# Delta stage: a tile's outputs copied by ScalarE at its first visit, added by VectorE at its second only

## The chip, the cores and the metric

The kernel runs on one core of a Trainium2 chip. The metric is the device time of one execution in microseconds (us); the median of three executions of the kernel before is 2783.21 us (2782.81 to 2783.5). The core has a matrix engine (TensorE, PE in the profile; its weight loads are listed apart as PEld), a vector engine (VectorE, DVE), an activation engine (ScalarE, ACT), GpSimd (POOL) and a queue of transfers (SyncE, SP). Each runs its own list of instructions in order, and they wait for each other through semaphores.

## The reference

One layer of an encoder: a normalised input is projected once; a short convolution and a bidirectional gated DeltaNet mix the tokens; an output projection, a router and a mixture of experts follow. The change lies in the DeltaNet scan. For each direction and each of 4 heads, with a state `S` (128 x 128):

```
def step(s, xs):
    qd, kd, wn, un, qkn, gl = xs
    v_new = un - jnp.einsum('bhid,bhde->bhie', wn, s)
    o = jnp.einsum('bhid,bhde->bhie', qd, s) + jnp.einsum('bhij,bhje->bhie', qkn, v_new)
    s = s * jnp.exp(gl)[..., None, None] + jnp.einsum('bhid,bhie->bhde', kd, v_new)
    return s, o
...
o_f = chunk_gated_delta(q, k, v, g_f, beta_f)
o_b = rev(chunk_gated_delta(rev(q), rev(k), rev(v), rev(g_b), rev(beta_b)))
o = o_f + o_b
```

There are 2048 tokens of a prompt and 256 of a sample, each a sequence of its own. What matters here is the last line: a token's output is the sum of what the forward scan and the backward scan give.

## The kernel before

The kernel is a row of stages (normalise, project, decays, delta, output, route, experts, finish), each of which ends before the next begins. The function `delta` works on 18 tiles of 128 tokens: 16 of the prompt, 2 of the sample. It has two lanes, `d` = 0 for the forward and `d` = 1 for the backward direction, which run side by side; names of buffers and semaphores carry the lane's number. At visit `c` lane 0 is at tile `c` and lane 1 at tile `15 - c` (in the prompt), or lane 0 at 16, 17 and lane 1 at 17, 16 (in the sample).

Every engine runs the same loop (`run`): in step `a` it prepares tile `a` (inverse of the triangular matrix by blocks, in `A`, a pair of PSUM buffers per lane, named delta_prep in the profile) and scans tile `c = a - 1` (in `B`, the PSUM pair named delta_scan). The order in a step is the order of the code; nothing schedules it. After step 17 comes one with `a` = None, which scans the last tile.

What a step does, in the names that the change and the prediction touch:

- TensorE (`step`, with `scan`, `turn_keys`, `queries`): local matrices of the next tile (L1088), at the end of a step; then, in the next step, the keys turned (L1050), `scan` part 0 (keys times state, L1038, delta_keT), the queries (L1038, out of delta_qkv, which wait for `kdec_set`, since they overwrite the buffer that the turned keys stood in), part 1 (L1038, delta_R times delta_rv, which waits for `rv_set` and for `R_copied`), part 2 (delta_qdT), the inverse in three levels (L1045) with parts 3 and 4 of the scan between them, and `join` (L1111, L1113). Part 4 finishes a tile's output in `B[0]` and raises `o_ready`.
- VectorE: `solve` (L1238 to L1245, a chain of 15 small operations that waits for L1088 through `local_ready`), `residual` (L1181, delta_rv), then its share of the inverse, `decayed`, `advance`, `block_sums` (L1222, L1227, which release L1088), and at the end of the step `emit` (L1198) for both lanes: `O[tile] = B[0] + O[tile]`, out of PSUM and SBUF into SBUF. `emit` raises `o_added`, for which part 0 of the next scan of the same lane waits, as it overwrites `B[0]`.
- ScalarE: `kdec` (L1002, which raises `kdec_set`), `eg`, the decays, the new values (L991, delta_vn), its share of the inverse (L1014), the next values (L985), the far half of R (L1022) and the corners of R (L1025, which raise `R_copied`); after these `kdec` of the next step.
- GpSimd: the masks (L939, L912, L919) and the keys and queries grown by their decay (L928, L929).

The whole of `O` (18 tiles of 128 x 512) is zeroed by GpSimd in the stage before (L751), so `emit` can add at both visits.

Of the kernel before, what the change touches and what calls it, by code (L numbers as in the profile page):

```python
# [26 lines left out]
ACT = mybir.ActivationFunctionType  # L27
# [5 lines left out]
NT = T // P  # L33
# [3 lines left out]
HEADS = 4  # L37
# [775 lines left out]
def delta(nc, k, gates, gc_rows, feat, O):  # L813
# [12 lines left out]
    with ExitStack() as ctx:  # L826
        b = Bufs(nc, ctx, "delta_")
        L = []
        for d in range(2):
            v = {n: b.sb(f"{n}{d}", [P, HEADS, P]) for n in "masked eg near rv vn S".split()}  # L830
# [17 lines left out]
        E = [{n: b.sem(f"{n}{d}") for n in sems} for d in range(2)]  # L848
# [12 lines left out]
        def tile(d, s):  # L861

            if isinstance(s, int) and s >= LT_TILES:
                return s if d == 0 else NT - 1 - (s - LT_TILES)
            return s if d == 0 else s * -1 + (LT_TILES - 1)

        def run(eng, step):

            for a in range(NT):
                step(a, a - 1 if a else None, a % 2)  # L870
            step(None, NT - 1, 0)

        def more(a):
            return not isinstance(a, int) or a + 1 < NT

        def second(a):
            return not isinstance(a, int) or a >= 2

        def state(c):

            return c + 2 if isinstance(c, int) and c >= LT_TILES else c + 1

        @block.sync
        def _(sp):
            def step(a, c, r):
                if a is None:
                    return
                for d, v, e in lanes:

                    if second(a):  # L890
                        sp.wait_ge(e["masked"], a - 1)
                        sp.wait_ge(e["eg_set"], a - 1)
                    sp.dma_start(v["row"][r][:, :, :].rearrange("p h c -> p (h c)"),
                                 gc_rows[d, bass.ds(tile(d, a), 1), :].rearrange("a n -> (a n)").partition_broadcast(P)).then_inc(e[f"row_loaded{r}"], 16)
                for d, v, e in lanes:

                    if second(a):
                        sp.wait_ge(e["qdT_set"], a - 1)
                        sp.wait_ge(e["qk"], a - 1)
                    sp.dma_start(v["in"][r][:, :, :], feat[0:3 * HEADS, :, bass.ds(tile(d, a) * P, P)]  # L900
                                 .rearrange("c p t -> p c t")).then_inc(e[f"loaded{r}"], 16)

            run(sp, step)

        @block.gpsimd
        def _(pool):
# [41 lines left out]
            mask_row(0, 0)  # L948
            nearest(0, 0)
            run(pool, step)  # L950

        @block.scalar
        def _(act):
            def take_gates(a):
                for d, v, e in lanes:

                    if a >= 3:
                        act.wait_ge(e["kdec_set"], a - 2)
                        act.wait_ge(e["S_set"], state(a - 3) + 1)
                    act.activation(v["gs"][a % 3][:, :], gates[:, d, bass.ds(tile(d, a), 1), :].rearrange("p a c -> p (a c)"), ACT.Copy).then_inc(e["gates_set"], 1)  # L960

            def grow(a, r):
                for d, v, e in lanes:
                    act.wait_ge(e[f"row_loaded{r}"], (a - r) * 8 + 16)
                    wait_if_any(act, e["qdT_set"], a)
                    act.activation(v["eg"][:, :, :], v["row"][r][:, :, :], ACT.Exp).then_inc(e["eg_set"], 1)

            def decay(d, a, r):
                v, e = L[d], E[d]
                act.wait_ge(e["gates_set"], a + 1)  # L970
                act.wait_ge(e["masked"], a + 1)
                if second(a):
                    act.wait_ge(e["lt_set"], a - 1)
                    act.wait_ge(e["qkT_set"], a - 1)
                for h in range(HEADS):
                    m = act.activation(v["dec"][r][:, h, :], v["masked"][:, h, :], ACT.Exp, bias=v["gs"][a % 3][:, h:h + 1])
                m.then_inc(e["dec_set"], 1)

            def values(a, c, r):
                for d, v, e in lanes:  # L980
                    act.wait_ge(e["vturned"], a + 1)

                    if second(a):
                        act.wait_ge(e["rv_set"], c)
                    act.activation(v["vtok"][r][:, :, :], v["B"][1][:, :, :], ACT.Copy).then_inc(e["vtok_set"], 1)  # L985

            def new_values(c):
                for d, v, e in lanes:
                    act.wait_ge(e["Tv_ready"], c + 1)
                    wait_if_any(act, e["o_ready"], c)  # L990
                    act.activation(v["vn"][:, :, :], v["B"][1][:, :, :], ACT.Copy).then_inc(e["vn_set"], 1)  # L991

            def step(a, c, r):
                if a is None:
                    new_values(c)
                    return
                for d, v, e in lanes:
                    act.wait_ge(e["kturned"], a + 1)
                    if second(a):
                        act.wait_ge(e["kv_ready"], c)  # L1000
                    for h in range(HEADS):
                        m = act.activation(v["kdec"][r][:, h, :], v["A"][1][:, h], ACT.Copy, scale=v["gs"][a % 3][:, 4 + h:5 + h])  # L1002
                    m.then_inc(e["kdec_set"], 1)
                grow(a, r)
                if more(a):
                    take_gates(a + 1)
                    decay(0, a + 1, 1 - r)
                if c is not None:
                    new_values(c)
                for l in range(NL):  # L1010
                    for d, v, e in lanes:
                        act.wait_ge(e["X_ready"], a * NL + (l + 1))
                        late = HALF[d][1] if l == NM else slice(0, P)
                        act.activation(v["Xc"][late, :, :], v["A"][1][late, :, 0:64], ACT.Copy).then_inc(e["X_set"], 1)  # L1014
                    if l == 0 and more(a):
                        decay(1, a + 1, 1 - r)
                if more(a):
                    values(a + 1, a, 1 - r)
                for d, v, e in lanes:
                    early, late = HALF[d]  # L1020
                    act.wait_ge(e["dR_ready"], a * NL + NL)
                    act.activation(v["R"][r][early, :, late], v["A"][1][early, :, 64:P], ACT.Copy, scale=-1.0).then_inc(e["far_set"], 1)  # L1022
                for d, v, e in lanes:
                    for q in CORNERS:
                        m = act.activation(v["R"][r][q, :, q], v["Rc"][q, :, :], ACT.Copy)  # L1025
                    m.then_inc(e["R_copied"], 1)

            take_gates(0)
            for d in range(2):
                decay(d, 0, 0)  # L1030
            values(0, None, 0)
            run(act, step)

        @block.tensor
# [141 lines left out]
        def _(dve):  # L1176
# [15 lines left out]
            def emit(d, c):  # L1192

                v, e = L[d], E[d]
                dve.wait_ge(e["o_ready"], c + 1)
                wait_if_any(dve, E[1 - d]["o_added"], c)
                out = O[:, bass.ds(tile(d, c), 1), :].rearrange("p a (h c) -> p (a h) c", h=HEADS)
                dve.tensor_tensor(out, v["B"][0][:, :, :], out, ALU.add).then_inc(e["o_added"], 1)  # L1198

# [58 lines left out]
            def step(a, c, r):  # L1258
                if a is None:
                    residual(c, 1 - r)  # L1260
                    for d in range(2):
                        advance(d, c)
                        emit(d, c)
                    return
# [28 lines left out]
                if c is not None:  # L1293
                    for d in range(2):
                        emit(d, c)
# [33 lines left out]
def wait_if_any(eng, sem, value):  # L1329

    if not isinstance(value, int) or value > 0:
        eng.wait_ge(sem, value)
# [904 lines left out]
```

## Time and profile before

| what | value |
|---|---|
| median of 3 executions | 2783.21 us |
| the profiled execution, its own time | 2783.14 us |
| its span in the trace | 2781.4 us |
| 440 us of the delta stage (940 to 1380 us): PE, DVE, ACT, POOL busy | 410.3, 332.1, 219.0, 281.8 us |
| the additions of L1198 | 36, 678 ns each |
| a step of the loop, from one L1088 to the next | 26.03 us |
| TensorE clock granted in that stretch | 1.00 |

The delta stage takes some 494 us of the span, from 884.6 to 1378.6 us. In it each engine's instructions recur from step to step. A row of the timeline gives the start in us, the time until the last instruction of the row ended, the engine, the line, the operation, output and inputs, how many instructions it merges, and in brackets how long the engine had been idle before and what released it. Ends of matrix products are modelled; the starts of their weight loads (PEld) are the firmer mark.

### The profile page before, as it was taken

To read this page: it belongs to the slowest core of one execution; us is meant where nothing else is said; L and a number is where in the kernel's file an instruction comes from. 1 tells how busy PE (TensorE), PEld (TensorE's weight loads), DVE (VectorE), ACT (ScalarE), POOL (GpSimd) and SP (SyncE) were. 2 spreads that over 40 slices of the span, in tenths; PEclk is the share of its full clock that TensorE was granted. 3 is DMA by queue.
4 is the path that set the end of the run, shared out by engine and by line. 5 is a ranking of instruction groups with operands and counts; after the bars stand their busy time and mean duration, and the time that the engine had idled before them with its cause. 6 is when DMAs were issued, how large, how long until landed. Compare 5 with 4: busy or idle time off the path is not lost. (4 is left out here: it accounts for less than half of the span.)

```text
span 2781.4 us, 48440 instructions
## 1 busy us (share of the span) xinstructions
PE 2505.7 (90%) x16673; PEld 2204.2 (79%) x16674; DVE 1779.7 (64%) x2170; ACT 1037.5 (37%) x2282; POOL 1230.4 (44%) x913
## 2 busy tenths in 40 slices
PE   5999999999995999999799984988999999999990
PEld 4999999999993888888678863776887888878870
DVE  7366566565562777777533338699668666687773
ACT  6155164262362555455332222322323333233324
POOL 3222122212212766666322212566557655676660
PEclk9999999999997999999999986999999999999995
DMA  4012112111112222222154443796678777877777
GB/s 163 20 59 70 33 45 68 40 44 58 49 45 76 86 87 75 88 86 74 56 168 147 143 150 142 246 372 221 191 223 293 230 223 219 298 253 241 247 258 287
DMA packets 223053, 408.38 MB, mean 147 GB/s; under 512 B 14408, under 2 KB 103736, under 8 KB 222904
## 3 DMA queue, kind: packets, MB, share of 16 engines
q1 hardware_dynamic: 207624, 350.91, 36.0%
q0 software_dynamic: 15296, 55.59, 8.4%
q8 instruction: 97, 1.59, 0.2%
q14 instruction: 36, 0.29, 0.0%
HBM read 326.01 MB, written 80.44 MB: 146 GB/s over the span
## 5 line engine op out<-in xcount | busy, mean ns | idle before, releaser
L508 PE MATMUL project_proj<-hT_high,project_w_high 128*128 128x412 f32 (+3 forms) x1392 | 474.8, 341 | 28.0 <-POOL project_w_low L465 18.4
L508 PE MATMUL project_proj<-hT_high,project_w_low 128*128 128x412 f32 (+3 forms) x1392 | 474.2, 341 | 0.0
L508 PE MATMUL project_proj<-hT_low,project_w_high 128*128 128x412 f32 (+3 forms) x1392 | 474.1, 341 | 0.0
L1982 PE MATMUL experts_h<-experts_w_high,experts_xT_high 128*128 x832 | 338.6, 407 | 19.5 <-DVE experts_w_low L1882 11.7
L1882 DVE TENSOR_TENSOR experts_w_low<-experts_w_whole,experts_w_high 128x2048 fp32r<-128x2048 f32 x128 | 337.8, 2639 | 4.4
L1982 PE MATMUL experts_h<-experts_w_low,experts_xT_high 128*128 x832 | 334.1, 402 | 0.0
L1982 PE MATMUL experts_h<-experts_w_high,experts_xT_low 128*128 x832 | 329.0, 395 | 0.0
L470 POOL TENSOR_TENSOR project_squares_low<-project_squares_whole,project_squares_high 128x410 fp32r<-128x410 f32 (+1 forms) x72 | 75.7, 1051 | 538.8 <-ACT project_squares_high L608 538.7
L508 PEld LDWEIGHTS project_proj<-hT_high,project_w_high 128*128 128x128 f32 (+1 forms) x1392 | 260.8, 187 | 34.9 <-POOL project_w_low L465 19.8
L1880 DVE CAST experts_w_high<-experts_w_whole 128x2048 fp32r<-128x2048 f32 x128 | 195.4, 1527 | 114.5 <-DMA experts_w_whole<-in_w_dram 114.2
L508 PEld LDWEIGHTS project_proj<-hT_high,project_w_low 128*128 128x128 f32 (+1 forms) x1392 | 260.6, 187 | 5.0 <-issue 0.9
L508 PEld LDWEIGHTS project_proj<-hT_low,project_w_high 128*128 128x128 f32 (+1 forms) x1392 | 260.6, 187 | 4.8 <-issue 0.7
L1982 PEld LDWEIGHTS experts_h<-experts_w_high,experts_xT_high 128*128 128x128 f32 x832 | 158.0, 190 | 60.3 <-issue 21.6
L696 DVE RECIPROCAL lg<-lg 128x410 f32<-128x410 f32 (+2 forms) x72 | 183.7, 2551 | 33.2 <-ACT lg L616 31.0
L1982 PEld LDWEIGHTS experts_h<-experts_w_high,experts_xT_low 128*128 128x128 f32 x832 | 158.2, 190 | 39.6
L1982 PEld LDWEIGHTS experts_h<-experts_w_low,experts_xT_high 128*128 128x128 f32 x832 | 158.4, 190 | 33.7
L2003 PE MATMUL experts_ye<-experts_w_high,experts_gT_high 128*128 128x512 f32 x416 | 169.6, 408 | 15.7 <-POOL experts_gT_low L1941 10.3
L1930 POOL DMA_INDIRECT x_rows<-experts_yout,idx x52 | 116.7, 2244 | 129.9 <-ACT experts_yout L2060 126.4
L2003 PE MATMUL experts_ye<-experts_w_low,experts_gT_high 128*128 x416 | 166.7, 401 | 0.0
L1895 DVE CAST experts_w_high<-experts_w_whole 128x2048 fp32r<-128x2048 f32 x64 | 87.0, 1359 | 123.4 <-PE experts_ye L2003 123.4
L2060 ACT ACTIVATE experts_yout<-experts_ye,slot_gate 128x512 f32<-128x512 f32 x104 | 70.7, 689 | 254.4 <-POOL experts_silu L1952 131.9
L939 POOL TENSOR_TENSOR delta_M<-delta_lt,lvl 128x512 f32<-128x512 f32 x108 | 137.2, 1303 | 63.2 <-PE delta_prep L1111 63.2
(306 smaller groups left out, 5254.3 us busy)
## 6 DMA issues: line engine op xcount, KB each, us to landing
experts_w_whole<-in_w_dram SPq DMA_DIRECT2D x128, 1024.0 KB, 9.0
experts_w_whole<-in_w_dram SPq DMA_DIRECT2D x32, 2048.0 KB, 15.2
delta_qkv<-feat SPq DMA_DIRECT2D x36, 768.0 KB, 4.6
project_w_whole<-in_w_tiles_dram SPq DMA_DIRECT2D x28, 512.0 KB, 3.9
feat<-project_out SPq DMA_DIRECT2D x48, 205.0 KB, 2.0
x_rows<-output_x SPq DMA_DIRECT2D x19, 512.0 KB, 6.5
xn_rows<-output_xn SPq DMA_DIRECT2D x19, 512.0 KB, 6.6
normalise_x<-in_x_dram SPq DMA_DIRECT2D x18, 512.0 KB, 3.5
```

Of the source, the lines that this page charges most:

```text
L470: pool.tensor_tensor(sq_low[:, 0:cols], sq[:, 0:cols], sq_high[:, 0:cols].bitcast(F32), ALU.subtract).then_inc(sq_split, 1)
L508: r = pe.matmul(dst, w[s][:, kt, 0:m], x[:, kt, lo:hi], start=kt == 0 and i == 0, stop=kt == KD - 1 and i == 2)
L696: dve.reciprocal(r, r).then_inc(inverted, 1)
L939: pool.tensor_tensor(v["M"][:, l], v["lt"][r][:, :, :], bcast(k["lvl"][:, d, l, :], HEADS, 1), ALU.mult).then_inc(e["M_set"], 1)
L1880: dve.tensor_copy(high, loaded).then_inc(e["w_high_set"], 1)
L1882: m = dve.tensor_tensor(low, loaded, high.bitcast(F32), ALU.subtract)
L1895: dve.tensor_copy(w2_high[:, :, cols], w2_whole[:, p, :, cols]).then_inc(e["w2_high_set"], 1)
L1930: pool.indirect_dma_start(out=x2_rows[:, :], out_offset=bass.IndirectOffsetOnAxis(ap=y_ix, axis=0), in_=yo[:, :], in_offset=None, compute_ ...
L1982: m = pe.matmul(out[:, :], x[p][:, kt, :], w, start=kt == 0 and i == 0, stop=kt == KD - 1 and i == 2)
L2003: m = pe.matmul(Y[n][:, :], g[:, c, :], w, start=c == 0 and i == 0, stop=c == FF // P - 1 and i == 2)
L2060: m = act.activation(yo[:, c * 512:(c + 1) * 512], Y[c][:, :], ACT.Copy, scale=y_gate[q])
```

## The change

At a tile's first visit (by either lane) ScalarE copies `B[0]` to `O`; at its second visit VectorE adds, as before. A new helper says which visit it is:

```
+        def visited(d, c):
+            other = next(n for n in range(NT) if tile(1 - d, n) == tile(d, c))
+            return (other, 1 - d) < (c, d)
...
+            def emit_first(d, c):
+                v, e = L[d], E[d]
+                if visited(d, c):
+                    return
+                act.wait_ge(e["o_ready"], c + 1)
+                out = O[:, bass.ds(tile(d, c), 1), :].rearrange("p a (h c) -> p (a h) c", h=HEADS)
+                act.activation(out, v["B"][0][:, :, :], ACT.Copy).then_inc(e["o_added"], 1)
...
             def step(a, c, r):
                 if a is None:
                     new_values(c)
+                    for d in range(2):
+                        emit_first(d, c)
                     return
...
                     act.activation(v["R"][r][early, :, late], v["A"][1][early, :, 64:P], ACT.Copy, scale=-1.0).then_inc(e["far_set"], 1)
+                if c is not None:
+                    for d in range(2):
+                        emit_first(d, c)
                 for d, v, e in lanes:
                     for q in CORNERS:
...
             def emit(d, c):
                 v, e = L[d], E[d]
+                if not visited(d, c):
+                    return
                 dve.wait_ge(e["o_ready"], c + 1)
-                wait_if_any(dve, E[1 - d]["o_added"], c)
+                dve.wait_ge(e["o_added"], c)
+                dve.wait_ge(E[1 - d]["o_added"], c)
```

First visits are `c` = 0 to 7 and 16, in both lanes: 18 copies. Second visits are `c` = 8 to 15 and 17: 18 additions. `O` is still zeroed in the stage before.

ScalarE from the end of step 1 into step 2, before (`O` is the output buffer, `delta_R`, `delta_kdec` and `delta_eg` as above; the digit behind a name is the lane, then the buffer):

```order
L985 ACTIVATE delta_vtok1_0<-delta_scan11 128x512
L1022 ACTIVATE delta_R0_1<-delta_prep01 64x4x64
L1022 ACTIVATE delta_R1_1<-delta_prep11 64x4x64
L1025 ACTIVATE delta_R0_1<-delta_Rc0 64x4x64 x2
L1025 ACTIVATE delta_R1_1<-delta_Rc1 64x4x64 x2
L1002 ACTIVATE delta_kdec0_0<-delta_prep01,delta_gs0_2 128x128 x4
```

The same place after the change, where the lines have higher numbers:

```order
L999 ACTIVATE delta_vtok1_0<-delta_scan11 128x512
L1038 ACTIVATE delta_R0_1<-delta_prep01 64x4x64
L1038 ACTIVATE delta_R1_1<-delta_prep11 64x4x64
L991 ACTIVATE O<-delta_scan00 128x512
L991 ACTIVATE O<-delta_scan10 128x512
L1044 ACTIVATE delta_R0_1<-delta_Rc0 64x4x64 x2
L1044 ACTIVATE delta_R1_1<-delta_Rc1 64x4x64 x2
L1018 ACTIVATE delta_kdec0_0<-delta_prep01,delta_gs0_2 128x128 x4
```

Two copies now stand between the far half and the corners of R, ahead of `kdec` of the next step. The same pair stands there in steps 1 to 8 and in step 17.

VectorE at the same turn of the steps, before (`delta_spread` is what L1088 multiplies, `delta_X8` the small solution):

```order
L1222 TENSOR_REDUCE delta_blk1<-delta_near1 128x4x8
L1227 TENSOR_TENSOR delta_spread<-delta_blk1,unit8 128x256
L1198 TENSOR_TENSOR O<-delta_scan00,O 128x512
L1198 TENSOR_TENSOR O<-delta_scan10,O 128x512
L1238 TENSOR_TENSOR delta_prep10<-delta_prep00,delta_X8 128x8x7
```

and after:

```order
L1244 TENSOR_REDUCE delta_blk1<-delta_near1 128x4x8
L1249 TENSOR_TENSOR delta_spread<-delta_blk1,unit8 128x256
L1260 TENSOR_TENSOR delta_prep10<-delta_prep00,delta_X8 128x8x7
L1263 TENSOR_TENSOR delta_X8<-unit8,delta_prep10 128x8x7
```

The two additions are gone there; in steps 9 to 16 and in the last one they stand where they stood. TensorE, GpSimd and the queue have the same instructions in the same order.

## Rows read from the trace of the kernel before

**Rows 1.** Waits in 940 to 1380 us: who waited for whom, total us, times, longest.

```profile
DVE delta_Rc L1282 <- PE delta_prep L1045: 83.6, 50, 3.4
PE delta_prep L1088 <- issue: 20.1, 16, 1.3
```

**Rows 2.** Timeline, VectorE, turn from step 4 to step 5.

```profile
1028.14 1.50 DVE L1227 TENSOR_TENSOR delta_spread<-delta_blk,unit 128x256 f32<-128x256 f32 x1
1029.56 1.28 DVE L1198 TENSOR_TENSOR O<-delta_scan,O 128x512 f32<-128x512 f32 x2
1030.88 0.22 DVE L1238 TENSOR_TENSOR delta_prep<-delta_prep,delta_X 128x56 f32<-128x56 f32 x1
...
1034.34 1.29 DVE L1181 TENSOR_TENSOR delta_rv<-delta_vtok,delta_scan 128x512 f32<-128x512 f32 x2
```

**Rows 3.** Timeline, TensorE and its weight loads, the same turn.

```profile
1029.74 1.10 PE L1088 MATMUL delta_prep<-delta_spread,block 128*128 128x512 f32 x2 [1.25 <-issue]
...
1030.67 1.04 PE L1050 MATMUL delta_prep<-ident,delta_qkv 128*128 128x128 f32 x8
...
1031.44 1.86 PEld L1038 LDWEIGHTS delta_scan<-delta_S,delta_keT 128*128 128x128 f32 x16
...
1033.23 1.87 PEld L1038 LDWEIGHTS delta_prep<-delta_qkv 128*128 128x128 f32 x16
...
1035.10 1.86 PEld L1038 LDWEIGHTS delta_scan<-delta_rv,delta_R 128*128 128x128 f32 x16
```

**Rows 4.** Timeline, ScalarE, the same turn.

```profile
1027.46 1.06 ACT L985 ACTIVATE delta_vtok<-delta_scan 128x512 f32<-128x512 f32 x2
1028.52 0.78 ACT L1022 ACTIVATE delta_R<-delta_prep 64x256 f32<-64x256 f32 x2
1029.32 1.71 ACT L1025 ACTIVATE delta_R<-delta_Rc 64x256 f32<-64x256 f32 x4
1031.31 2.17 ACT L1002 ACTIVATE delta_kdec<-delta_prep,delta_gs 128x128 f32<-128x128 f32 x8 [0.28 <-PE delta_prep L1050]
```

**Rows 5.** Timeline, turn from step 0 to 1, where no addition stands.

```profile
926.36 1.04 PE L1050 MATMUL delta_prep<-ident,delta_qkv 128*128 128x128 f32 x8
...
926.56 0.22 DVE L1238 TENSOR_TENSOR delta_prep<-delta_prep,delta_X 128x56 f32<-128x56 f32 x1 [2.62 <-PE delta_prep L1088]
...
927.85 2.17 ACT L1002 ACTIVATE delta_kdec<-delta_prep,delta_gs 128x128 f32<-128x128 f32 x8
...
929.04 2.00 PEld L1038 LDWEIGHTS delta_prep<-delta_qkv 128*128 128x128 f32 x16
...
930.02 1.29 DVE L1181 TENSOR_TENSOR delta_rv<-delta_vtok,delta_scan 128x512 f32<-128x512 f32 x2
...
930.96 1.87 PEld L1038 LDWEIGHTS delta_scan<-delta_rv,delta_R 128*128 128x128 f32 x16
```

**Rows 6.** Timeline, ScalarE, two copies out of PSUM in step 1.

```profile
932.37 1.28 ACT L991 ACTIVATE delta_vn<-delta_scan 128x512 f32<-128x512 f32 x2
```

**Rows 7.** Timeline, step 17, whose solve starts later than in other steps.

```profile
1347.68 1.28 DVE L1181 TENSOR_TENSOR delta_rv<-delta_vtok,delta_scan 128x512 f32<-128x512 f32 x2
...
1348.44 1.86 PEld L1038 LDWEIGHTS delta_scan<-delta_rv,delta_R 128*128 128x128 f32 x16 [0.93 <-issue]
```

**Rows 8.** Timeline, turn from step 17 to the last scan.

```profile
1365.23 1.28 DVE L1198 TENSOR_TENSOR O<-delta_scan,O 128x512 f32<-128x512 f32 x2
...
1366.52 1.86 PEld L1038 LDWEIGHTS delta_scan<-delta_S,delta_keT 128*128 128x128 f32 x16
...
1366.59 0.78 ACT L1022 ACTIVATE delta_R<-delta_prep 64x256 f32<-64x256 f32 x2 [0.83 <-PE delta_prep L1113]
1367.39 1.71 ACT L1025 ACTIVATE delta_R<-delta_Rc 64x256 f32<-64x256 f32 x4
1367.79 0.69 DVE L1181 TENSOR_TENSOR delta_rv<-delta_vtok,delta_scan 128x512 f32<-128x512 f32 x1 [1.28 <-PE delta_scan L1038]
1368.53 1.86 PEld L1038 LDWEIGHTS delta_scan<-delta_rv,delta_R 128*128 128x128 f32 x16
```

## The prediction

> **What bounds the kernel now.** I read the waits of the delta stage first. The one engine that others wait for is TensorE, and VectorE's largest idle time is behind its products of the inverse. TensorE itself has one regular gap, 1.3 us ahead of L1088, once in each of the 16 turns of the loop [rows 1]. I then read the timeline around one turn (step 4 to 5), an engine at a time, since the change touches just that place, and asked of each start which event came last.
>
> L1088 starts at 1029.74, behind `delta_spread` (VectorE, 1028.14 + 1.50 = 1029.64). So the gap is VectorE's last block sums, which stand ahead of the additions in VectorE's order, and not the additions [rows 2, 3]. From L1088 on TensorE works without a gap. The additions run from 1029.56 to 1030.84, and the solve (L1238) starts at 1030.88, which looks as if it had waited for them. But it also starts 0.21 us behind the first turned keys (1030.67) [rows 2, 3], and at the turn from step 0 to 1, where no addition stands and VectorE had been idle for 2.62 us waiting for L1088, the same distance is 926.56 - 926.36 = 0.20 us [rows 5]. So TensorE's L1088 and the additions end together, within 0.01 us. This is the reading on which most hangs.
>
> Next, what sets part 1 of the scan (the load at 1035.10)? Three things could: TensorE's own pace, the residual, or `kdec` through the queries.
> - Pace: 16 loads took 1033.23 - 1031.44 = 1.79 us, so the next 16 would be through at 1035.02 [rows 3].
> - Residual: where it is surely last, part 1 follows its start by 1348.44 - 1347.68 = 0.76 us [rows 7]. 1034.34 + 0.76 = 1035.10, which is the start seen [rows 2, 3]. So the residual sets it, by 0.08 us.
> - `kdec`: in step 1 the queries follow its start by 929.04 - 927.85 = 1.19 us and part 1 by 930.96 - 927.85 = 3.11 us; the residual would have allowed 930.02 + 0.76 = 930.78, so there it was `kdec` [rows 5]. At the turn I look at it starts at 1031.31 [rows 4] and would allow 1034.42. It has 0.68 us of room.
>
> **The change part by part.** *VectorE loses 18 additions.* In steps 1 to 8 a pair of 1.28 us goes [rows 2]. The solve can't start earlier, since L1088 ends no earlier: worth 0.01 us a step, taken as 0. What hid the additions is TensorE's L1088, 1.10 us plus its signal. The pair of step 17 (1365.23 to 1366.51) stands ahead of the residual, which waits for TensorE until 1367.79 anyway [rows 8]: 0.
>
> *ScalarE gains 18 copies, PSUM to SBUF, 128 x 512.* No such copy into `O` is in the trace; the same form and size is L985, a pair of which holds the engine for 1.06 us, from 1027.46 to the start of the next at 1028.52 [rows 4]. The other pair of this form, L991, took 1.28 us in one piece [rows 6]. From below, the pair of half the size (L1022) takes 0.78 us [rows 4]. I take 1.06. The wait that comes with each copy, for `o_ready`, has ended by then: TensorE does part 4 of the scan before `join`, and L1022 already needed the end of `join`. Behind the pair are queued the corners of R, `kdec`, `eg`, the gates and a decay. The corners start at 1029.32 + 1.06 = 1030.38, end 1.71 us later at 1032.09, and `kdec` starts at 1032.11, with the 0.02 us that lie between L1022's end and L1025 now [rows 4]. It was at 1031.31, so it is 0.80 us late against 0.68 us of room. Part 1 comes at 1032.11 + 3.11 = 1035.22 instead of 1035.10: 0.12 us. TensorE is what everybody follows from there until L1088, so nothing gives this back in the step, and ScalarE meets TensorE again at `join`, so nothing is carried on either. Eight turns (into steps 2 to 9): 8 x 0.12 = 1.0 us. With 0.78 us for the pair `kdec` comes at 1031.83, which allows 1034.94: 0. With 1.28 us it is 8 x 0.34 = 2.7 us. The rest of what is queued there is waited for much later: new values are wanted by part 3 of the scan, behind level 1 of the inverse.
>
> The Trainium skill ("ScalarE: Activation LUTs", the section on what a table load costs) gives an ACTIVATE with immediate scale and bias 186 ns + 0.833 ns an element, and an overlap of about 93 ns between neighbours; an estimate from it is 613 ns for one copy and 1.13 us for a pair, against 1.06 us in the trace. By the page the sum would be 8 x 0.07 = 0.6 us higher. [...] What speaks against the move is where the copies queue.
>
> *The last turn, step 17 into the last scan.* `O` of visit 16 is a first visit, so ScalarE copies it, and it can do so only behind L1022, which is released by `join` at its very end. Part 0 of the last scan overwrites `B[0]` and waits for `o_added`. Before, that was the pair at 1365.23, done before TensorE was through with `join`, and part 0 started at 1366.52 [rows 8]. Now the first copy starts at 1367.39, where the corners start now, ends 0.58 us later (half a pair is 0.53 to 0.64), and the load follows a signal by 0.10 us (1.19 less half of `kdec`'s 2.17 [rows 5]), at 1368.07. That is 1.5 us later than 1366.52. What follows is serial: residual, part 1, new values, parts 3 and 4, end of the stage. The residual's first half ends at 1367.79 + 1.5 + 0.69 = 1369.98, and the first corners at 1367.39 + 1.06 + half of 1.71 = 1369.3, so the corners aren't last. Cost 1.5 us, from 1.3 (half of 0.78) to 1.6 (half of 1.28). In the loop the same wait is free: copies would end at 1029.32 + 1.06 = 1030.38, part 0 starts at 1031.44 [rows 3, 4].
>
> *VectorE's remaining 18 additions* have one more wait each, raised a step earlier. No row prices a wait that is already met; the gap between the pair's end and L1238 is 0.04 us [rows 2], so at most 8 x 0.05 = 0.4 us in steps 9 to 16, taken as 0.
>
> Sum: 1.0 + 1.5 = 2.5 us, on the profiled execution's own 2783.14 us: 2785.6. The median shown is 0.07 us above that execution, so 2785.7. Ends of the unknown costs: 0 + 1.3 = 1.3 us (2784.5) and 2.7 + 1.6 + 0.4 = 4.7 us (2787.9).
>
> **Rivals.**
> 1. *The loop pays nothing.* ScalarE overlaps the copies with what stands around them, or the room is a little larger than 0.68 us. For it: `kdec` exceeds its room by only 0.12 us, and no copy into `O` is in the trace. Against: step 1 shows the distance of 3.11 us directly. Time: 2783.2 + 1.5 = 2784.7.
> 2. *The solve does start earlier.* If the additions' end, and not L1088, released L1238, the residual would come earlier, but part 1 then runs into TensorE's pace at 1035.02, 0.08 us earlier, in eight turns 0.6 us, and `kdec` would have to be out of the way too. Time: 2783.2 - 0.6 + 1.5 = 2784.1. Against it stand the 0.20 us of step 1. To be measurably faster each of eight steps would need 0.7 us, and TensorE has no gap that the additions cause.
> 3. *Slower, measurably.* The copies into `O` hold ScalarE much longer than those into delta_vtok, because VectorE and GpSimd work next to them. With e for a pair, the cost is 8 x (e - 0.94) + e/2 + 0.97, which passes 5.6 us at e = 1.43. At 1.6 us a pair it would be 5.3 + 1.8 = 7.1 us: 2790.3. Against: both pairs of this form in the trace are at or below 1.28 us.
> 4. *The change doesn't do what it says.* The instruction order shows 18 copies and 18 additions, so this is out.
>
> **How the numbers follow.** A measurement here can tell 0.2% (5.6 us) from no change. Forecast 0.78; rival 1 0.10; rival 2 0.04; rival 3 0.04; 0.04 for something I haven't seen, half of it on each side. The first three all lie within 0.2% of before, and so does a part of the rest. Faster 0.02, no change 0.93, slower 0.05. Range: the bounds give 2784.5 to 2787.9; rival 2 takes the lower end to 2783.6, and a little is added on both sides for what the other stages vary by: 2783.3 to 2788.5.
>
> **What would show it.** L1238 still about 0.2 us behind the first turned keys in steps 2 to 9, VectorE idle ahead of it for about 1.3 us behind L1088. `kdec` at those turns without idle time ahead of it, some 0.8 us later against L1088. The period from one L1088 to the next 26.15 us for the early steps and 26.03 us for the later. The load of part 0 of the last scan behind a wait for ScalarE of 1.5 us. I would be wrong if the early period fell below 26.03 us (then VectorE's additions did bind something), or if it rose by 0.5 us or more (then the copies are dearer or `kdec` has less room).

## The result, and the profile after

| | before | changed |
|---|---|---|
| median of 19 executions each | 2783.21 us (2779.9 to 2786.5) | 2787.73 us (2785.3 to 2790.4) |
| ratio to before, 95% interval | | 1.0018 (1.0011 to 1.0025) |
| span of the profiled execution | 2781.4 us | 2785.2 us |
| the stretch from step 2's L1088 to the first ScalarE instruction of the output stage | 427.00 us | 430.42 us |
| of it the eight turns from step 2 to step 10 | 208.26 us | 208.52 us |
| of it the seven turns from step 10 to step 17 | 182.24 us | 182.42 us |
| of it step 17, the last scan and the way into the output stage ("last turn") | 36.50 us | 39.48 us |

The changed kernel is slower by 4.5 us between the medians (3 to 7 us by the interval). 2787.7 us lies in the range given (2783.3 to 2788.5), 2 us above the forecast, and 0.18% is just within the 0.2% that was called no change, though the interval reaches beyond it. The lower rows are taken from starts of TensorE's weight loads of L1088 (L1107 after the change) in the timeline. The turns repeat from execution to execution within a few hundredths of a us, while whole executions of one kernel lie 5 to 7 us apart, so these rows show what the device times can't. Of each kernel they come from one profiled execution. Of the 3.4 us in the stretch 3.0 are in the last turn.

The timeline of the changed kernel, turn from step 3 to 4, the place of [rows 2 to 4]; L1107 is L1088 of before, L1044 the corners of R, L1018 `kdec`, L1200 the residual, L1260 the solve, L1057 the scan and the queries:

```profile
1003.96 1.08 ACT L991 ACTIVATE O<-delta_scan 128x512 f32<-128x512 f32 x2
1004.39 1.10 PE L1107 MATMUL delta_prep<-delta_spread,block 128*128 128x512 f32 x2 [1.26 <-issue]
1004.93 1.70 ACT L1044 ACTIVATE delta_R<-delta_Rc 64x256 f32<-64x256 f32 x4
1005.32 1.04 PE L1069 MATMUL delta_prep<-ident,delta_qkv 128*128 128x128 f32 x8
1005.52 0.23 DVE L1260 TENSOR_TENSOR delta_prep<-delta_prep,delta_X 128x56 f32<-128x56 f32 x1 [1.24 <-PE delta_prep L1107]
1006.65 2.17 ACT L1018 ACTIVATE delta_kdec<-delta_prep,delta_gs 128x128 f32<-128x128 f32 x8
1007.87 1.97 PEld L1057 LDWEIGHTS delta_prep<-delta_qkv 128*128 128x128 f32 x16
1008.99 1.29 DVE L1200 TENSOR_TENSOR delta_rv<-delta_vtok,delta_scan 128x512 f32<-128x512 f32 x2
1009.76 1.87 PEld L1057 LDWEIGHTS delta_scan<-delta_rv,delta_R 128*128 128x128 f32 x16
```

The solve starts 0.20 us behind the first turned keys, as with the additions in front of it (0.21 in [rows 2, 3]), and VectorE now stands idle for 1.24 us there. `kdec` starts 2.26 us behind L1107, where it was 1.57 behind L1088. Part 1 starts 3.11 us behind `kdec` and 0.77 us behind the residual, the distances found before for each where it is last (3.11 and 0.76): both now bind, within 0.01 us. The waits of 940 to 1380 us say the same of the whole loop (total us, times, longest):

```profile
DVE delta_prep L1260 <- PE delta_prep L1107: 9.9, 8, 1.2
ACT delta_kdec L1018 <- PE delta_prep L1069: 2.3, 8, 0.3
```

VectorE has eight new waits of 1.2 us, in the turns where the additions went, and `kdec` waits only in the eight turns without copies. The gap ahead of L1107 is where it was, 1.26 us.

The last turn of the changed kernel, to be read beside [rows 8]:

```profile
1367.64 0.78 ACT L1038 ACTIVATE delta_R<-delta_prep 64x256 f32<-64x256 f32 x2 [0.83 <-PE delta_prep L1132]
1368.44 1.08 ACT L991 ACTIVATE O<-delta_scan 128x512 f32<-128x512 f32 x2
1369.11 3.19 PEld L1057 LDWEIGHTS delta_scan<-delta_S,delta_keT 128*128 128x128 f32 x16 [1.61 <-issue]
...
1370.99 0.69 DVE L1200 TENSOR_TENSOR delta_rv<-delta_vtok,delta_scan 128x512 f32<-128x512 f32 x1 [4.63 <-PE delta_scan L1057]
1372.17 2.23 PEld L1057 LDWEIGHTS delta_scan<-delta_rv,delta_R 128*128 128x128 f32 x16
```

Part 0 waits 1.61 us, until 0.67 us behind the start of the first copy, as forecast. But its 16 loads then take 3.19 us instead of 1.86. The row by windows shows why (busy us of PE, PEld, DVE, ACT and POOL, then granted clock, DMA share, GB/s):

```profile
1369.00:1373.00 4.00, 3.86 (x20) 3.90 (x21) 0.99 (x2) 2.06 (x6) 0.00 (x0) 0.57 0.02 4
```

The granted clock is 0.57 there, mostly the lower of the two levels (1.2 GHz), where before it was 1.00. The lower level holds from 1369.46 to 1372.87, through most of part 0 and the start of part 1:

```profile
1369.46:1372.87 3.41, 3.41 (x19) 3.41 (x18) 0.86 (x2) 1.60 (x5) 0.00 (x0) 0.50 0.02 5
```

TensorE had been idle for 1.61 us, and for 1.03 us shortly before that, with 0.57 us of loads between.

### The profile page after: what moved, and what is told of

Its sections match the earlier page's. It is cut to its first block and busy times, and to the rows that moved or that the text cites. A ratio compares the mean times of both kernels' runs of the same rounds, so it can differ in the third digit from the quotient of the medians.

```text
span 2785.2 us, 48424 instructions
## 1 busy us (share of the span) xinstructions
PE 2504.4 (90%) x16673; PEld 2203.2 (79%) x16674; DVE 1767.3 (63%) x2152; ACT 1044.6 (38%) x2300; POOL 1231.8 (44%) x913
```

## The experiments

Times are medians, or a single execution where the table says "one"; "stretch", "turn" and "last turn" are as in the table above, from one profiled execution each. The rows were measured in four rounds, and in these the kernel before took 2781.8, 2782.0 (a single execution), 2783.6 and 2782.3 us, so times of different rows differ by up to 2 us for that reason alone. A ratio is against the kernel before in the same round.

| kernel | time, us | ratio (95% interval) | turns with copies / without | last turn | stretch |
|---|---|---|---|---|---|
| last visit added by VectorE | 2781.9 | 1.0000 (0.9991 to 1.0009) | 26.08 / 26.03 | 36.50 | 427.5 |
| only visit 16 copied | 2785.5 | 1.0014 (1.0005 to 1.0023) | none / 26.03 | 38.04 | 428.5 |
| wait filled with products | 2786.7 | 1.0017 (1.0008 to 1.0026) | 26.08 / 26.03 | 38.05 | 429.1 |
| copies early | 2783.8 | 1.0006 (0.9997 to 1.0015) | 26.03 / 26.03 | 36.49 | 427.2 |
| changed, again | 2786.6, one | | 26.07 / 26.03 | 39.49 | 430.4 |
| only visit 16, again | 2786.9, one | | none / 26.03 | 39.45 | 429.9 |
| last copies later | 2790.1, one | | 26.07 / 26.03 | 42.02 | 432.9 |
| two copies each | 2795.5, one | | 27.04 / 26.03 | 40.80 | 439.5 |
| VectorE's order changed | 2772.8 | 0.9961 (0.9947 to 0.9974) | none / 25.28 | 36.75 | 415.9 |
| the same, copies early | 2774.5 | 0.9967 (0.9955 to 0.9979) | 25.28 / 25.28 | 36.76 | 415.9 |
| the same, copies late | 2779.6, one | | 26.24 / 25.28 | 38.29 | 425.1 |
| VectorE's order, corners early | 2765.2 | 0.9937 (0.9923 to 0.9950) | none / 25.03 | 36.73 | 412.1 |

### The last visit added by VectorE

```
-            return (other, 1 - d) < (c, d)
+            return c == LT_TILES or (other, 1 - d) < (c, d)
```

> The change, but visit 16 (both lanes) is added by VectorE as before; ScalarE copies visits 0 to 7 only. My theory: the changed kernel's extra 4.5 us are mostly the last turn, where part 0 of the last scan waits 1.5 us for ScalarE's first copy and then runs at a granted clock of 0.57, which costs another 1.5 us; the loop pays 0.03 us a turn. Expected: part 0 of the last scan starts right behind join, no fall of the clock, the stretch from step 2's L1088 to the first ScalarE instruction of the output stage 427.3 us (before 427.0, changed 430.4), time 2783.5. Rival (the copies in the loop are what costs): the stretch stays near 430 and the time near 2787.

It came as my theory has it: a last turn of 36.50 us, as before, and a stretch of 427.5 (before 427.0). The time is that of the kernel before in the same round (2781.8 us). Part 0 of the last scan stands right behind `join`:

```profile
1366.73 1.86 PEld L1057 LDWEIGHTS delta_scan<-delta_S,delta_keT 128*128 128x128 f32 x16
```

### Only visit 16 copied

```
-            return (other, 1 - d) < (c, d)
+            return c < LT_TILES or (other, 1 - d) < (c, d)
```

(The two waits of VectorE's `emit` are also left out at visit 0, where there is nothing to wait for.)

> The other half: only visit 16 is copied by ScalarE, visits 0 to 7 are added by VectorE as before. My theory: the stretch from step 2's L1088 to the output stage 430.0 us (3.0 for the last turn), time 2786.3, turns of 26.03 us throughout. Rival (the loop's copies cost): 427.0 us and 2783.2.

The loop is that of before, turn by turn, and the time goes up by 0.14%, so the last turn carries the loss. But the profile did not show what I expected of the clock: the same wait, and behind it no fall.

```profile
1365.78 1.86 PEld L1057 LDWEIGHTS delta_scan<-delta_S,delta_keT 128*128 128x128 f32 x16 [1.61 <-issue]
```

The last turn is 1.54 us longer than before, not 3.0. My theory was wrong in that it took the fall for certain. One more profiled execution of this kernel and one of the changed kernel followed.

> Visit 16 alone copied, once more, one look. Theory A: the last turn may take 38.0 or 39.5 us. Theory B: 38.0 us again.

> The changed kernel once more, one look, since the profiled execution of the changed kernel showed a granted clock of 0.57 behind the 1.6 us wait of TensorE and that of the kernel with visit 16 alone copied did not, with the same wait. Theory A (the fall depends on when in time the idle comes, so it happens in some executions): the last turn takes 39.5 us in some and 38.0 us in others. Theory B (the copies of the loop have to do with it): 39.5 us here again, always, and 38.0 us always without them.

The kernel with one pair now showed the fall, and the changed kernel showed it again. Theory B is out, since the kernel without the loop's copies had the fall too. With the same wait of 1.61 us, five profiled executions gave three falls (changed twice, only visit 16 once) and two without (only visit 16 once, and the kernel "the same, copies late" below). So the fall comes in some executions and not in others, as theory A has it; that the moment of the idle time decides is not shown. Part 0 in the second execution of this kernel:

```profile
1368.38 2.63 PEld L1057 LDWEIGHTS delta_scan<-delta_S,delta_keT 128*128 128x128 f32 x16 [1.61 <-issue]
```

### The last copies later

```
-                if c is not None:
+                if c is not None and c != LT_TILES:
...
+                if c == LT_TILES:
+                    for d in range(2):
+                        emit_first(d, c)
```

(The added lines stand behind the corners of R.)

> The change, with the pair of visit 16 moved behind the corners of R in ScalarE's order, 1.7 us later. The wait of part 0 of the last scan should grow from 1.5 to 3.2 us, and the clock should fall behind it in any execution if the length of the idle time is what counts: last turn 36.5 + 3.2 + 1.5 = 41.2 us. Without a fall 39.7 us. Rival (the wait in the profile is not for ScalarE's copy): the last turn stays at 38.0 to 39.5 us.

The copies ran 1.7 us later and part 0 waited for them, 3.34 us, with the fall behind it:

```profile
1370.01 1.08 ACT L991 ACTIVATE O<-delta_scan 128x512 f32<-128x512 f32 x2
1370.67 3.49 PEld L1060 LDWEIGHTS delta_scan<-delta_S,delta_keT 128*128 128x128 f32 x16 [3.34 <-issue]
```

The last turn is 42.02 us. Part 0 starts 3.91 us behind the last load group of `join`, against 0.64 before, so 3.3 of the 5.5 us are the wait and 2.2 the clock. I had put 1.5 on the clock; the kernel with two copies each has 2.0 us of wait and 4.3 us in all, again 2.3 for the clock. The price of a fall is not fixed, and the trace shows what it goes with. The lower level lasted twice as long here as in the changed kernel, and began while TensorE still waited:

```profile
1369.07:1375.90 6.83, 5.20 (x24) 5.23 (x25) 1.37 (x2) 1.96 (x5) 0.00 (x0) 0.50 0.00 0
```

TensorE was busy for 5.20 us of these 6.83 and lost 2.2, and in the changed kernel it was busy for all of the 3.41 us and lost 1.4: both times 0.42 to 0.43 us for each busy us at the lower level. The kernel with two copies each gives the same (5.22 us busy, 2.3 lost).

### The wait filled

```
                 if a is None:
+                    for h in (0, 1, 2, 3, 0, 1):
+                        pe.matmul(L[0]["A"][0][:, h], k["ident"][:, :], k["ident"][:, :], start=h == 0, stop=True, skip_group_check=True)
                     for n in range(5):
                         s(n)
```

> The change, with six 128 x 128 products of the identity into a free PSUM buffer (L[0][A][0], read by nobody) on TensorE between join of step 17 and part 0 of the last scan, so that TensorE is busy while it waits for the copy. My theory (the slow part 0 is the clock, which fell because TensorE stood idle): part 0 takes 1.9 us of loads instead of 3.2, granted clock near 1.00 in it, the last turn costs 1.5 us instead of 3.0, the stretch 428.9 us, time 2786.2. Rival (part 0 is slow because it waits for the second copy, or works beside ScalarE's copies on PSUM): it stays at 3.2 us and the stretch at 430.4.

The wait stayed, and this execution had no fall:

```profile
1367.73 1.42 PEld L1165 LDWEIGHTS delta_prep<-ident 128*128 128x128 f32 x12
1369.27 1.86 PEld L1057 LDWEIGHTS delta_scan<-delta_S,delta_keT 128*128 128x128 f32 x16
```

```profile
1369.00:1373.00 4.00, 4.00 (x35) 3.73 (x34) 1.38 (x2) 2.75 (x7) 0.00 (x0) 1.00 0.02 4
```

The copies stand beside part 0 as before, and it takes 1.86 us, so working beside ScalarE's copies is not what slowed it; the two executions without a fall and without these products say the same. The last turn is 38.05 us, 1.43 less than in the changed kernel. That the products prevent the fall is not shown: this is one profiled execution, and two of the five without them had no fall either. Nor can the device time tell the two kernels apart (1.0017 against 1.0018).

### The copies early

```
                 for l in range(NL):
+                    if l == NM and c is not None:
+                        for d in range(2):
+                            emit_first(d, c)
...
-                if c is not None:
-                    for d in range(2):
-                        emit_first(d, c)
```

> The change, with the pair of copies moved up in ScalarE's order: ahead of its share of join (L1014 of the last level), where ScalarE waits 3.7 us for TensorE. My theory: both copies run in that wait (the outputs are finished there, since part 4 of the scan stands before join on TensorE), kdec is on time again and part 0 of the last scan waits for nothing: the stretch 427.0 us, time 2783.2, the same as before, since the additions taken from VectorE were hidden. Rival A (the second copy comes too late and delays join by up to 0.5 us a turn): 431 us. Rival B (VectorE's additions did cost something): below 426.5 us.

```profile
1024.02 0.60 ACT L991 ACTIVATE O<-delta_scan 128x512 f32<-128x512 f32 x1 [0.70 <-PE delta_scan L1057]
1026.18 0.60 ACT L991 ACTIVATE O<-delta_scan 128x512 f32<-128x512 f32 x1 [1.57 <-PE delta_scan L1057]
1027.02 0.78 ACT L1033 ACTIVATE delta_Xc<-delta_prep 64x256 f32<-64x256 f32 x2 [0.24 <-PE delta_prep L1130]
...
1031.57 2.17 ACT L1018 ACTIVATE delta_kdec<-delta_prep,delta_gs 128x128 f32<-128x128 f32 x8 [0.29 <-PE delta_prep L1069]
```

Each copy runs in a wait of ScalarE, the second done 0.24 us before `join` wants the engine, and `kdec` waits for TensorE again. Turns and last turn are those of before: 18 additions less on VectorE, and nothing gained (a stretch of 427.2 us against 427.0). Rivals A and B are out.

### Two copies each

```
+                act.activation(v["spare"][:, :, :], v["B"][0][:, :, :], ACT.Copy)
                 act.activation(out, v["B"][0][:, :, :], ACT.Copy).then_inc(e["o_added"], 1)
```

> The change, with a second copy of B[0] by ScalarE (into a spare buffer, read by nobody) ahead of each of its copies into O: a dose for the place of the copies in the loop. My theory (kdec had 0.68 us of room, which one pair, about 0.97 us long where it overlaps the instruction behind it, less the 0.28 us that ScalarE stood idle, just uses up; whatever comes on top is paid in full): a turn 26.07 + 1.0 = 27.1 us in the eight turns, 26.03 in the others; the last turn's wait 0.5 us longer; stretch from step 2's L1088 to the output stage 439 to 440 us. Rival (ScalarE is slack in the loop, and the 0.03 us a turn come from elsewhere): turns of 26.07 us, stretch 431 us.

```profile
1004.84 0.60 ACT L991 ACTIVATE delta_spare<-delta_scan 128x512 f32<-128x512 f32 x1
...
1006.76 1.70 ACT L1045 ACTIVATE delta_R<-delta_Rc 64x256 f32<-64x256 f32 x4
...
1008.49 2.18 ACT L1019 ACTIVATE delta_kdec<-delta_prep,delta_gs 128x128 f32<-128x128 f32 x8
1009.69 2.00 PEld L1058 LDWEIGHTS delta_prep<-delta_qkv 128*128 128x128 f32 x16 [0.89 <-ACT delta_kdec L1019]
```

Four copies hold ScalarE for 1.92 us, TensorE waits 0.89 us for `kdec`, and a turn is 0.97 us longer than with two. The first pair costs 0.03 us a turn and the second 0.97: the room was just one pair wide.

### VectorE's order changed

The gap ahead of L1088, 20 us in all [rows 1], had nothing to do with the additions: it is 1.26 us with them and without. It is VectorE's work behind its share of the inverse: the state of lane 1 and the block sums that release L1088. This run does the state of each lane one level of the inverse earlier (against the kernel before).

```
                     if l == 0:
                         if more(a):
                             for d in range(2):
                                 decayed(d, a + 1, 1 - r)
+                        if c is not None:
+                            advance(0, c)
                     else:
-                        if c is not None:
-                            advance(l - 1, c)
                         if more(a):
                             block_sums(l - 1, a + 1)
+                        if l == 1 and c is not None:
+                            advance(1, c)
```

> The kernel before, with VectorE's order in a step changed, not the work: the state of lane 0 is advanced at the end of level 0 (before: level 1), that of lane 1 at the end of level 1 (before: level 2), so that behind level 2 only the block sums of lane 1 stand, which release L1088. Theory (the gap of 1.3 us ahead of L1088 is VectorE's last three groups, and the two additions behind them are hidden by L1088): the gap shrinks to 0.2 to 0.7 us, a turn 25.2 to 25.7 us, 16 turns 5 to 13 us less, time 2770 to 2777. Rival (the state of lane 0 now stands ahead of level 1 on VectorE and delays the inverse on TensorE by as much): turns of 26.0 us or more, time 2783 or more.

```profile
1024.93 1.28 DVE L1227 TENSOR_TENSOR delta_spread<-delta_blk,unit 128x256 f32<-128x256 f32 x1
1026.14 1.27 DVE L1198 TENSOR_TENSOR O<-delta_scan,O 128x512 f32<-128x512 f32 x2
1026.29 0.30 PEld L1088 LDWEIGHTS delta_prep<-delta_spread,block 128*128 128x128 f32 x2 [0.19 <-issue]
...
1027.08 1.71 ACT L1025 ACTIVATE delta_R<-delta_Rc 64x256 f32<-64x256 f32 x4
1027.46 0.22 DVE L1238 TENSOR_TENSOR delta_prep<-delta_prep,delta_X 128x56 f32<-128x56 f32 x1
...
1028.81 2.17 ACT L1002 ACTIVATE delta_kdec<-delta_prep,delta_gs 128x128 f32<-128x128 f32 x8
```

The gap is 0.19 us instead of 1.36 (both from PEld rows), a turn 25.28 us, the time 0.39% less. And ScalarE has become late: `kdec` starts right behind the corners, with no idle time.

The kernel before shows one more thing about this gap, which no run tried. `delta_spread` of lane 0 takes 0.43 us, with GpSimd idle beside it; that of lane 1, the same form and the one that releases L1088, takes 1.50 us [rows 2], and starts while GpSimd is at L939:

```profile
1023.78 0.43 DVE L1227 TENSOR_TENSOR delta_spread<-delta_blk,unit 128x256 f32<-128x256 f32 x1
1026.82 2.53 POOL L939 TENSOR_TENSOR delta_M<-delta_lt,lvl 128x512 f32<-128x512 f32 x2 [3.78 <-PE delta_prep L1111]
```

So in each of 16 turns 1.1 us of the gap is the longer time of this one instruction. That GpSimd's work makes it longer is likely and not shown.

With the copies early in the same order:

> The same order of VectorE's work together with the change, its copies placed early in ScalarE's order (ahead of its share of join). Theory: as without the copies to 0.1 us a turn, since VectorE's additions are still hidden by L1088. Rival (with the gap closed the additions become what the solve waits for): the eight turns with copies 0.3 us or more shorter than the eight with additions.

Turns are 25.28 us with copies and with additions alike. The rival is out; the wait of VectorE behind L1107 is still there, 1.2 us in each of eight turns:

```profile
DVE delta_prep L1260 <- PE delta_prep L1107: 9.9, 8, 1.2
```

With the change as it stands in the same order:

> VectorE's new order, with the change as it stands (copies between the far half and the corners of R). In the new order kdec has no room left, so by my theory each of the eight turns with copies costs a whole pair: 25.28 + 0.97 = 26.25 us against 25.28 in the others. Rival (part of the pair is still hidden): 25.3 to 25.8 us.

```profile
1003.60 1.09 ACT L991 ACTIVATE O<-delta_scan 128x512 f32<-128x512 f32 x2
1004.57 1.70 ACT L1044 ACTIVATE delta_R<-delta_Rc 64x256 f32<-64x256 f32 x4
1006.29 2.17 ACT L1018 ACTIVATE delta_kdec<-delta_prep,delta_gs 128x128 f32<-128x128 f32 x8
```

A turn with copies is 0.96 us longer than one without: the 0.97 us for which the pair holds ScalarE (1003.60 to 1004.57) is paid in full.

### VectorE's order and the corners early

```
                 for l in range(NL):
+                    if l == NM:
+                        for d, v, e in lanes:
+                            act.wait_ge(e["R_set"], a * NL + NL)
+                            for q in CORNERS:
+                                m = act.activation(v["R"][r][q, :, q], v["Rc"][q, :, :], ACT.Copy)
+                            m.then_inc(e["R_copied"], 1)
...
                         pe.wait_ge(e["R_copied"], c + 1)
+                        pe.wait_ge(e["far_set"], c + 1)
```

(and without the corners at the end of the step, with VectorE's order as above, against the kernel before)

> The kernel before with VectorE's new order (as in the run that shortened the gap ahead of L1088) and with ScalarE's corners of R moved up into its wait ahead of join; part 1 of the scan waits for the far half of R as well, which is long there. In the new order kdec runs without idle time ahead of it and part 1 of the scan follows it by 3.11 us, so ScalarE sets the turn. Theory: with the corners gone from there kdec starts 0.9 us earlier, part 1 comes at TensorE's own pace or 0.76 us behind the residual, whichever is later, 0.25 us earlier than now: a turn 25.0 us, time 2769. Rival (the corners in the wait ahead of join end too late and delay join, since the second lane's can start only at the end of the inverse): turns of 25.3 us or more, time 2773 or more.

```profile
1021.82 1.71 ACT L1015 ACTIVATE delta_R<-delta_Rc 64x256 f32<-64x256 f32 x4 [1.77 <-DVE delta_Rc L1285]
1023.74 0.78 ACT L1020 ACTIVATE delta_Xc<-delta_prep 64x256 f32<-64x256 f32 x2 [0.22 <-PE delta_prep L1113]
...
1027.03 2.17 ACT L1002 ACTIVATE delta_kdec<-delta_prep,delta_gs 128x128 f32<-128x128 f32 x8 [0.85 <-PE delta_prep L1052]
```

The corners end 0.2 us before `join` wants ScalarE, `kdec` waits for TensorE again, and a turn is 25.03 us. At 2765.2 us, 0.63% less than the kernel before in the same round, this version is faster than the kernel before and the changed one.

## Why the prediction was right, and what it missed

- *The additions on VectorE were hidden.* Right. The distance of 0.20 us to the turned keys held with the additions gone, and moving the copies out of everyone's way gained nothing, in the old order and in the new. Rival 2 did not come.
- *`kdec` has 0.68 us of room and part 1 follows it by 3.11 us.* Right: part 1 came 3.11 us behind it in the changed kernel, and the second pair in a row was paid in full.
- *Eight turns cost 1.0 us.* Mis-sized: 0.26 us. The term took the pair to hold ScalarE for 1.06 us, as L985 does. But L1022 behind L985 waits for `join`, while the corners behind the copies wait for nothing and start at 1004.93, before the pair's recorded end at 1005.04. The pair held the engine 0.97 us, `kdec` came 0.69 us later, and a turn grew by 0.03 us instead of 0.12. The Trainium skill ("ScalarE: Activation LUTs", "What ACT_TABLE_LOAD costs") gives an overlap of about 93 ns between ACTIVATEs that follow each other at once; the trace agrees with 0.11 us behind the copies, but not for every neighbour: the corners start 0.02 us behind the end of the far half in [rows 4]. I had allowed the overlap inside the pair and not behind it. This is rival 1, to which I gave 0.10, in all but the last 0.03 us a turn.
- *The last turn costs 1.5 us.* The wait was right in place and size: part 0 starts 2.19 us behind the last load group of `join`, against 0.64 before, 1.55 us. What it missed is the clock: most of part 0 and the start of part 1 ran at the lower level, another 1.43 us in this execution, and none in two others with the same wait. The prediction added the wait to a chain whose durations it took from before, without asking whether TensorE would still be granted 1.00 behind an idle time that it had never had there.
- *The remaining additions' extra waits cost nothing.* Right for six of the seven turns from step 10 on (26.02 to 26.04). The last of them, step 16 to 17, is 0.20 us longer: in the changed kernel the residual starts 0.23 us behind the end of the solve, against 0.03 to 0.04 in every other turn. The turn is longer in every kernel that has the loop's copies and the old order, with the copies early too, and in none of the others. What makes it was not tried.
- *The slower rival* (a pair of 1.43 us or more) did not come: 0.97.

The sum of 2.5 us stands against 3.42 us in the stretch: 0.7 too much in the loop, 1.5 too little in the last turn, 0.2 not foreseen. The first two errors have opposite signs, so the total is nearer than its terms, and that part is luck; without a fall of the clock the stretch would have been some 2.0 us longer. The medians are 4.5 us apart, their interval begins at 3.1. What of the last microsecond is real stays open: between the two profiled executions 0.4 us lie outside the stretch (0.6 more ahead of it, 0.2 less behind), less than executions of one kernel differ there, and nothing outside the delta stage was tried.

## What to carry to other kernels

Before moving work off an engine, look at what its next instruction waits for: 18 additions of 0.68 us were worth nothing, since TensorE's product ended with them, and two reorderings that took nothing away gave 0.63%. The place in the receiving engine's queue is the price of a move: the same copies cost nothing in a wait ahead of `join`, 0.03 us a turn where the room just held them, and 0.96 us a turn where it was used up. Look apart at the turn where the pattern breaks (here the last one), and when a move makes TensorE idle, put the possible fall of its clock into the sum beside the idle time (here 0.42 to 0.43 us for each busy us at the lower level, in three of the five executions with the short wait).

## What was not expected of the hardware

In the last scan TensorE's granted clock fell in three of the five profiled executions in which part 0 waited for 1.61 us (the changed kernel twice, only visit 16 once), and not in the other two, though the wait was the same to 0.01 us. It fell in both executions with a longer wait (2.1 and 3.3 us), and in none of the six in which part 0 did not wait (before, the last visit added by VectorE, copies early, and three with VectorE's order changed). The one execution in which six products filled the wait had no fall either. That a wait of TensorE goes with the fall is shown by these; what decides at 1.61 us is not.

Behind the short wait the clock stood at the lower level for 3.41 us, and behind the longer ones for 6.83 us, of which TensorE was busy for 5.2. A fall cost 1.4 us and 2.2 to 2.3 us (last turn, less 36.50 and less the wait).
